# Linear attention with W_out in one stage, memory attention with the router in another, and every mixing projection as three rounded products

**Profile.** How to read it: one execution, slowest core, us unless ns; L and a number is a source line. 1 busy time by engine, 2 the same in 40 slices (tenths; PEclk the granted TensorE clock), 3 DMA queues, 4 the chain that set the end, 5 groups by cost and what they waited for, 6 DMA issues and landing times.

```text
span 10281.8 us, 143834 instructions
## 1 busy us (share of the span) xinstructions
PE 9336.2 (91%) x42608; PEld 6906.8 (67%) x42609; DVE 7181.0 (70%) x11627; ACT 5016.0 (49%) x7553; POOL 750.3 (7%) x624
## 2 busy tenths in 40 slices
PE   6989989976658999966999999999999999999996
PEld 5768868865324555544777777777777777777774
DVE  4444545548425665537888888888888888888885
ACT  1213346651101111112666666666666666666664
POOL 0100000011000000000000000000000000000001
PEclk9999999988779999968999999999999999999998
DMA  7321134333431211111234333333333343333333
GB/s 278 135 81 73 73 114 124 125 112 113 137 134 61 68 65 63 58 44 67 84 120 140 103 122 102 103 119 120 104 122 102 120 139 104 128 95 121 102 120 88
DMA packets 286131, 1101.36 MB, mean 107 GB/s; under 512 B 42900, under 2 KB 53255, under 8 KB 246119
## 3 DMA queue, kind: packets, MB, share of 16 engines
q1 hardware_dynamic: 177606, 756.89, 20.3%
q0 software_dynamic: 54576, 196.54, 8.6%
q10 hardware_dynamic: 53872, 147.02, 4.0%
HBM read 2722.46 MB, written 288.92 MB: 293 GB/s over the span
## 4 chain that ended last, share of the span: by engine, by line
PE 52%; DMA 1%; issue 0%; ACT 0%; POOLq 0%; DVE 0%; POOL 0%; ACTq 0%; DVEq 0%
PE ex_hps L2806 24%; PE ex_yps L2806 16%; PE ex_hps L2818 10%; PE ex_tps L2794 3%; DMA out<-ex_y,ex_to 1%; DMA ex_xg<-x_rows,ex_idx 0%; ACT ex_to L2644 0%; DMA ex_gt<-slot_gates 0%; POOLq L2444 0%; DVE ex_y L2754 0%; ACT ex_xT_hi L2655 0%; POOL ex_tbl L2569 0%; POOLq L2599 0%; POOLq L2586 0%; ACTq L2644 0%
## 5 line engine op out<-in xcount | busy, mean ns | idle before, releaser
L2714 DVE TENSOR_TENSOR ex_w_lo<-ex_w,ex_w_hi 128x1024 fp32r<-128x1024 f32 x1800 | 2078.2, 1217 | 37.7 <-ACT ex_w_hi L2631 26.9
L2631 ACT ACTIVATE ex_w_hi<-ex_w 128x1024 fp32r<-128x1024 f32 x1800 | 1841.6, 1054 | 291.3 <-PE ex_hps L2806 249.1
L2721 DVE TENSOR_TENSOR ex_w_lo<-ex_w,ex_w_hi 128x1024 fp32r<-128x1024 f32 x1192 | 1432.0, 1222 | 95.1 <-ACT ex_w_hi L2639 14.8
L2639 ACT ACTIVATE ex_w_hi<-ex_w 128x1024 fp32r<-128x1024 f32 x1192 | 1266.7, 1063 | 333.3 <-PE ex_hps L2806 226.4
L2806 PE MATMUL ex_hps<-ex_w_hi,ex_xT_hi 128*128 128x512 f32 x3600 | 1123.2, 393 | 0.0
L2806 PE MATMUL ex_hps<-ex_w_lo,ex_xT_hi 128*128 128x512 f32 x3600 | 1111.8, 390 | 0.0
L2806 PE MATMUL ex_hps<-ex_w_hi,ex_xT_lo 128*128 128x512 f32 x3600 | 1108.9, 389 | 0.0
L2818 PE MATMUL ex_hps<-ex_w,ex_xT 128*128 128x512 f32 x2400 | 1056.0, 593 | 2.1 <-ACT ex_xT_hi L2655 1.6
L2818 PEld LDWEIGHTS ex_hps<-ex_w,ex_xT 128*128 128x128 f32 x2400 | 455.4, 190 | 518.0 <-issue 504.7
L2806 PEld LDWEIGHTS ex_hps<-ex_w_hi,ex_xT_lo 128*128 128x128 f32 x3600 | 675.7, 188 | 144.3
L2806 PEld LDWEIGHTS ex_hps<-ex_w_lo,ex_xT_hi 128*128 128x128 f32 x3600 | 675.6, 188 | 142.7
(11 more groups left out here) (426 smaller groups left out, 13573.7 us busy)
## 6 DMA issues: line engine op xcount, KB each, us to landing
ex_w<-in_exp_w SPq DMA_DIRECT2D x648, 2048.0 KB
ex_w<-in_exp_w SPq DMA_DIRECT2D x644, 1024.0 KB
ex_b<-in_exp_b SPq DMA_DIRECT2D x162, 1024.0 KB
ex_b<-in_exp_b SPq DMA_DIRECT2D x161, 512.0 KB
dl_qkv<-z_rows SPq DMA_DIRECT2D x96, 512.0 KB
p_x<-in_x_prompt SPq DMA_DIRECT2D x64, 512.0 KB
out<-in_cache_swa_k SPq DMA_DIRECT2D x8, 4080.0 KB
out<-in_cache_swa_v SPq DMA_DIRECT2D x8, 4080.0 KB
```

The costliest lines, as they stand in the source:

```text
L2631: act.activation(w_hi[:, u % RING, :], unit1(u), ACT.Copy).then_inc(u1_hi, 1)
L2639: act.activation(w_hi[:, (U1 + k) % RING, :], w2_sb[:, k, :], ACT.Copy).then_inc(u2_hi, 1)
L2714: dve.tensor_tensor(w_lo[:, u % RING, :], unit1(u), w_hi[:, u % RING, :], ALU.subtract).then_inc(u1_lo, 1)
L2721: dve.tensor_tensor(w_lo[:, (U1 + k) % RING, :], w2_sb[:, k, :], w_hi[:, (U1 + k) % RING, :], ALU.subtract).then_inc(u2_lo, 1)
```

**Starting point.**

| quantity | value |
|---|---|
| time, median of 3 runs | 10282.6 us (10282.38 to 10283.13) |
| the profiled execution | 10283.43 us, span 10281.8 us |
| TensorE matmul busy | 9336.2 us (91%) |
| VectorE busy | 7181.0 us (70%) |
| ScalarE busy | 5016.0 us (49%) |
| GpSimd busy | 750.3 us (7%) |
| granted TensorE clock, mean | 0.956 |

**Computes.**

```python
def combine_groups(outs, lses):
    w = jax.nn.softmax(jnp.stack(lses), axis=0)
    return jnp.sum(w[..., None] * jnp.stack(outs), axis=0)

def gla(q, k, v, log_a, s0):
    bsz, length, heads, dk = q.shape
    chunk = math.gcd(length, GLA_CHUNK)
    nc = length // chunk


    causal = jnp.tril(jnp.ones((chunk, chunk), dtype=bool))

    def step(state, inp):
        qc, kc, vc, gc = inp
        b = jnp.cumsum(gc, axis=2)
        o_inter = jnp.einsum('bhck,bhkv->bhcv', qc * jnp.exp(b), state)
        rel = jnp.where(causal[:, :, None], b[:, :, :, None, :] - b[:, :, None, :, :], -jnp.inf)
        att = jnp.einsum('bhtk,bhsk,bhtsk->bhts', qc, kc, jnp.exp(rel))
        o = o_inter + jnp.einsum('bhts,bhsv->bhtv', att, vc)
        b_last = b[:, :, -1:, :]
        new_state = jnp.exp(b_last[:, :, 0, :])[..., None] * state + jnp.einsum(
            'bhsk,bhsv->bhkv', kc * jnp.exp(b_last - b), vc)
        return new_state, o

    s_fin, o = lax.scan(step, s0.astype(jnp.float32), (chunks(q), chunks(k), chunks(v), chunks(log_a)))
    o = o.transpose(1, 0, 3, 2, 4).reshape(bsz, length, heads, v.shape[-1])
    return o.astype(v.dtype), s_fin.astype(s0.dtype)

def mix_out(x, o_a, o_b, br, p):
    lead = x.shape[:-1]
    o_b = rmsnorm(o_b, p['gla_out_g']).reshape(*lead, B_V_WIDTH) * jax.nn.silu(br)
    o = jnp.concatenate([o_a.reshape(*lead, A_WIDTH), o_b], axis=-1)
    return x + o @ p['w_out']

def memory_and_moe(h, mk, mv, p):
    lead = h.shape[:-1]
    hn = rmsnorm(h, p['norm2'])
    q = rmsnorm((hn @ p['mem_w_q']).reshape(*lead, MEM_HEADS, MEM_HEAD_DIM), p['mem_q_g'])
    s = jnp.einsum('blhd,bmhd->bhlm', q, mk, preferred_element_type=jnp.float32) * (MEM_HEAD_DIM ** -0.5)
    pr = jax.nn.softmax(s, axis=-1)
    o = jnp.einsum('bhlm,bmhd->blhd', pr, mv.astype(jnp.float32)).astype(h.dtype)
    h = h + o.reshape(*lead, MEM_WIDTH) @ p['mem_w_o']
    return h + moe(rmsnorm(h, p['norm3']), p)
```

**Change tried.** In `project` the rounding of the weights moves from VectorE alone to ScalarE (hi) and VectorE (lo), raw weights get three buffers for two, and the first rows of x are loaded first, the cache copies one pair of tiles later. `gla` becomes `gla_mix`: it also combines the groups, multiplies by W_out and adds x, and stores h; the scaling of the state moves to ScalarE, the norm gain into W_out. `attend_route` reads h and keeps memory attention and router. W_out, W_q and W_mo are held as hi and lo parts and multiplied as three fp32r products for each fp32 one. The cached keys and values of the first four samples are loaded ahead, in four buffers. The queries' gain moves into the keys.

```diff
-        w_raw = ph.sb("w_raw", [P, 2, KD, CH])
+        w_raw = ph.sb("w_raw", [P, 3, KD, CH])
...
+            def round_weights(c, lo, n):
+                act.wait_ge(w_loaded[c % 3], 16 * (c // 3 + 1))
+                for k in range(KD):
+                    act.activation(w_hi[:, k, lo:lo + n], w_raw[:, c % 3, k, 0:n], ACT.Copy, scale=g1c[:, k:k + 1]
+                                   ).then_inc(w_rounded, 1)
...
             chunks = weight_chunks()
-            for chunk in chunks[0:2]:
+            for chunk in chunks[0:3]:
                 load_weights(*chunk)
             norm_x(at(act, 0))
             take_x(at(act, 0))
-            for chunk in chunks[2:]:
-                act.wait_ge(w_split, chunk[0] - 1)
-                load_weights(*chunk)
-            step = step_b if part else step_a
-            all_steps(act, NT, step, lambda t: step(t, False))
+            act.wait_ge(g_in, 16)
+            if part:
+                round_weights(*chunks[0])
+                act.wait_ge(w_split, 1)
+                load_weights(*chunks[3])
+            for chunk in chunks[part:part + 2]:
+                round_weights(*chunk)
+            norm_x(at(act, 1))
+            round_weights(*chunks[part + 2])
+            steps(act, step_b if part else step_a)
...
+            def split_weights(c, lo, n):
+                for k in range(KD):
+                    dve.wait_ge(w_rounded, KD * c + k + 1)
+                    ins = dve.scalar_tensor_tensor(w_lo[:, k, lo:lo + n], w_raw[:, c % 3, k, 0:n], g1c[:, k:k + 1],
+                                                   w_hi[:, k, lo:lo + n], ALU.mult, ALU.subtract)
+                ins.then_inc(w_split, 1)
...
-def gla(nc, Z, out_g, state0, OB, new_prompt, new_sample):
+def gla_mix(nc, Z, out_g, state0, U, OAS, x_prompt, x_sample, w_out, H, new_prompt, new_sample):
...
+        u = ph.sb("u", [P, 2, 3, UW])
+        wt = ph.sb("wt", [P, 8, AH])
+        cat = ph.sb("cat", [P, 2, D])
+        catT_hi, catT_lo = ph.sb("catT_hi", [P, KD, P], F32R), ph.sb("catT_lo", [P, KD, P], F32R)
+        h = ph.sb("h", [P, 2, D])
+        w_raw = ph.sb("w_raw", [P, 2, D])
+        w_hi, w_lo = ph.sb("w_hi", [P, KD, D], F32R), ph.sb("w_lo", [P, KD, D], F32R)
...
+            def scale_state(t):
+                act.wait_ge(b_exp, t.now)
+                act.wait_ge(st_ready, t.back1)
+                act.wait_ge(o_ready, t.back1)
+                for j in range(NP):
+                    ins = act.activation(sc[:, j, :], st[:, j, :], ACT.Copy, scale=ec[:, t.p, j, 0:1])
+                ins.then_inc(sc_ready, 1)
+
+            def scale_update(t):
+                act.wait_ge(d_ready, t.now)
+                act.wait_ge(st_ready, t.back1)
+                for j in range(NP):
+                    ins = act.activation(dm[:, j, :], do_ps[:, j * VW:(j + 1) * VW], ACT.Copy,
+                                         scale=ec[:, t.p, j, 2:3])
+                ins.then_inc(dm_ready, 1)
...
+            def take_cat(m):
+                act.wait_ge(cat_turned, m.now)
+                act.wait_ge(y_ready[1], m.back1)
+                for j in range(2):
+                    act.activation(catT_hi[:, 4 * j:4 * j + 4, :], t_ps[j][:, :].rearrange("p (k r) -> p k r", r=P),
+                                   ACT.Copy).then_inc(cat_hi[j], 1)
...
+            def update_state(t):
+                dve.wait_ge(dm_ready, t.now)
+                dve.wait_ge(sc_ready, t.now)
+                for j in range(NP):
+                    for e in range(2):
+                        k, v = slice(e * BK, (e + 1) * BK), slice(e * BV, (e + 1) * BV)
+                        ins = dve.scalar_tensor_tensor(st[k, j, v], st[k, j, v], ec[k, t.p, j, 1:2], dm[k, j, v],
+                                                       ALU.mult, ALU.add)
+                ins.then_inc(st_ready, 1)
...
-                dve.tensor_tensor(o1[0:n, :].rearrange("p (h v) -> p h v", v=BV),
-                                  o_ps[t.p][0:n, :].rearrange("p (h v) -> p h v", v=BV), across(ors[0:n, :], BV), ALU.mult)
-                dve.drain()
-                dve.wait_ge(gr_ready, t.now)
-                dve.wait_ge(o_stored[t.p], t.dma)
-                dve.tensor_tensor(ob[0:n, t.p, :], o1[0:n, :], gr[0:n, t.p, :], ALU.mult).then_inc(ob_ready, 1)
+                dve.wait_ge(zb_loaded[t.p], t.dma)
+                dve.wait_ge(cat_turned, t.back2)
+                for i in range(BH):
+                    ins = dve.scalar_tensor_tensor(cat[0:n, t.p, AW + i * BV:AW + (i + 1) * BV],
+                                                   do_ps[0:n, i * BV:(i + 1) * BV], ors[0:n, i:i + 1],
+                                                   zb[0:n, t.p, CR + i * BV:CR + (i + 1) * BV], ALU.mult, ALU.mult)
+                ins.then_inc(ob_ready, 1)
+
+            def take_cat(m):
+                for j in range(2):
+                    dve.wait_ge(cat_hi[j], m.now)
+                    ins = dve.tensor_tensor(catT_lo[:, 4 * j:4 * j + 4, :],
+                                            t_ps[j][:, :].rearrange("p (k r) -> p k r", r=P),
+                                            catT_hi[:, 4 * j:4 * j + 4, :], ALU.subtract)
+                ins.then_inc(catT_ready, 1)
+
+            def add_x(m, j):
+                dve.wait_ge(x_loaded[m.p], m.dma)
+                dve.wait_ge(y_ready[j], m.now)
+                dve.tensor_tensor(h[:, m.p, j * HD:(j + 1) * HD], y_ps[j][:, :], h[:, m.p, j * HD:(j + 1) * HD],
+                                  ALU.add).then_inc(h_added[j], 1)
...
+            def mix_groups(t):
+                p = t.p
+                for g in range(3):
+                    v = u[:, p, g, 0:AW].rearrange("p (h d) -> p h d", d=AD)
+                    dve.tensor_tensor(v, v, across(wt[:, 1 + g, :], AD), ALU.mult)
+                dve.drain()
+                dve.wait_ge(cat_turned, t.back2)
+                dve.tensor_tensor(cat[:, p, 0:AW], u[:, p, 0, 0:AW], u[:, p, 1, 0:AW], ALU.add)
+                dve.drain()
+                dve.tensor_tensor(cat[:, p, 0:AW], cat[:, p, 0:AW], u[:, p, 2, 0:AW], ALU.add).then_inc(mixed, 1)
 
             def step(t):
+                if number(t) not in (0, 1):
+                    add_x(t.prev.prev, 1)
+                if number(t) != 0:
+                    take_cat(t.prev)
                 if is_sample(t):
-                    outputs(t.prev, P)
-                    dve.drain()
                     sample(t)
                     return
-                e = ec[:, t.p, :, :]
-                dve.wait_ge(b_exp, t.now)
-                dve.wait_ge(o_ready, t.back1)
-                dve.tensor_tensor(sc[:, :, :], st[:, :, :], e[:, :, 0:1].to_broadcast([P, NP, VW]), ALU.mult
-                                  ).then_inc(sc_ready, 1)
                 mask_att(t, P, tri[:, :])
+                update_state(t)
                 scale_qk(t.next)
-                dve.wait_ge(d_ready, t.now)
-                dve.tensor_tensor(dm[:, :, :], d_ps[:, :].rearrange("p (j v) -> p j v", j=NP),
-                                  halves[:, :, :, :].rearrange("p j e v -> p j (e v)"), ALU.mult)
-                dve.drain()
-                dve.tensor_tensor(dm[:, :, :], dm[:, :, :], e[:, :, 2:3].to_broadcast([P, NP, VW]), ALU.mult)
-                for j in range(NP):
-                    if j == 0:
-                        dve.drain()
-                    ins = dve.scalar_tensor_tensor(st[:, j, :], st[:, j, :], e[:, j, 1:2], dm[:, j, :],
-                                                   ALU.mult, ALU.add)
-                ins.then_inc(st_ready, 1)
+                if not is_sample(t.next):
+                    group_weights(t.next)
+                outputs(t, P)
                 if number(t) != 0:
-                    outputs(t.prev, P)
-                dve.drain()
+                    add_x(t.prev, 0)
+                if not is_sample(t.next):
+                    mix_groups(t.next)
...
+            def project(m, j, ks):
+                if ks[0] == 0:
+                    pe.wait_ge(catT_ready, m.now)
+                    pe.wait_ge(h_added[j], m.back1)
+                for k in ks:
+                    for i, (w, c) in enumerate(((w_hi, catT_hi), (w_lo, catT_hi), (w_hi, catT_lo))):
+                        ins = pe.matmul(y_ps[j][:, :], c[:, k, :], w[:, k, j * HD:(j + 1) * HD],
+                                        start=(k == 0 and i == 0), stop=(k == KD - 1 and i == 2))
+                if ks[-1] == KD - 1:
+                    ins.then_inc(y_ready[j], 1)
...
+                m = t.prev
                 sums(t.next)
...
+                update(t)
                 scores(t, P)
...
+                if number(t) != 0:
+                    project(m, 0, (0, 1, 2, 3))
+                output(t)
+                if number(t) != 0:
+                    project(m, 0, (4, 5, 6, 7))
                 turn_qk(t.next)
+                if number(t) != 0:
+                    project(m, 1, tuple(range(KD)))
+                turn_cat(t)
...
```

(166 more changed lines are left out.)

945 lines of the change are left out of this document (458 added, 487 removed).

**Outcome.** Faster: a run takes 5.0% less time than it did.

The changed kernel takes 9764.0 us (median of 4 runs, 9761.56 to 9766.06) against 10282.5 us, the median of 4 runs of the kernel before (10281.87 to 10283.13): ratio 0.9496, 95% interval 0.9479 to 0.9512. That is 518 us less. The profiled execution has a span of 9764.5 us.

The account below looks back on a forecast made before the run. The prediction took the old mixing stage to be bound by TensorE's matmul stream. First stage +307 us, second stage -715 and some 55 back in the projection made -463 in all: 9820 us, range 9700 to 9940.

Parts of the forecast that it names:

- The old mixing stage is bound by the matmul stream, and W_out's 14 us come off it: Old mixing stage: 42.7 us a tile, TensorE busy 1243 of 1366 us; moving W_out takes 14.0 us off each tile.
- The memory stage, 22.5 us a tile forecast: New memory stage: a tile falls to 22.5 us, losing W_out 14.0, projections 3.3 and 1.5, transposes about 1.
- nearly bound by VectorE as well: New memory stage: at 22.5 us a tile, VectorE would nearly be a limit too.
- The whole term: Memory stage in all: 59 + 1366 + 150 = 1575 us before, 45 + 32 x 22.5 + 95 = 860 after, -715.
- The linear-attention stage with W_out, 18.5 us a tile forecast: First stage: 18.5 us a tile, W_out filling TensorE's idle time; 697 us with weights and samples against 390, +307.
- The rounded products: W_out, query projection and W_mo: a rounded product costs 0.23 us, so 48 take 10.9 us and 24 take 5.5.
- The projection, 55 us forecast: Input projection: TensorE is idle 89 us in its first half; earlier weights give back some 55 us over both halves.
- The samples at the stage's end, 55 us forecast: End of the memory stage: preloaded caches take load waits out of the 150 us, leaving 95.
- The slow end that the prediction named: Both stages: VectorE and TensorE chains don't overlap, 16 + 17 and 18 + 20 us a tile, about 10,750 us; slower 0.02.

**Why the prediction was right, and where its steps were wrong.**

The forecast was 9820 us, 463 us faster than before, within 9700 to 9940; the kernel takes 9764.0, 518 us faster.

**The main cause.** The old mixing stage did W_out, memory attention and router, and two limits lay close together in it. One was TensorE's stream of matmuls: 40.9 us a tile, with TensorE busy 92% of the time. The other was a loop in which TensorE and VectorE wait for each other's results. The change takes work from both at once, W_out's products (14 us a tile) from TensorE and the combination of the three groups (6.1 us) from VectorE, and puts it into the linear-attention stage, where TensorE had been busy 228 of 390 us. Measured on the old stage, 1642.7 us with the memory keys ahead of it: leaving out three quarters of W_out's products gave 1683.6 us, leaving out the combination 1635.6, leaving out both 1427.1. In the changed kernel, putting the combination's work back into VectorE's queue took the memory stage from 919.2 to 1158.0 us. So what left both engines is a main part of the fall, and in the old order neither part pays without the other. It is not all of it, as the old order with both left out stands at 1427.1 us and the new stage at 919.2. The memory stage fell by 723.5 us, of which 594.7 lie in 31 tiles, 70.2 ahead of them and 58.6 in the samples at the end; the linear-attention stage grew by 249.2, the projection's start gave 45.7, and the rest moved by under 4 us.

**"The old mixing stage is bound by the matmul stream, and W_out's 14 us come off it": incomplete as a mechanism, though the sum held.** The first half held: with the combination left out and all of W_out kept, a tile still took 40.9 us. The second half does not hold by itself. With a quarter of W_out left the kernel took 10323.7 us, no faster than before, and a tile took 43.6 us. In the tile looked at, TensorE waited 7.75 us for VectorE, and its granted clock was 0.85 for 1.00. By an estimate from busy shares and tile lengths, some 4.7 of the 10.3 us taken out came back as slower instructions and 8.3 as waits; at full clock the loop would be about 39 us long. The sum came out because the combination, which the prediction counted only as a cost of the linear-attention stage, left VectorE in the same step.

**The memory stage, 22.5 us a tile forecast: 21.4 measured, and "nearly bound by VectorE as well" held.** VectorE is busy 405.6 of 650 us there, yet the combination's 6.1 us, put back, cost 7.1 a tile. The whole term was -715 us, the stages' difference is -723.5. That it came so close is in part luck. The start was read as 42.7 us a tile, the stage's window over 32 tiles, while the tiles follow each other at 40.9. The query projection was priced from one tile where it took 8.73 us, while in most it takes 7.13, so rounding takes some 1.6 us off it and not 3.3. These two errors cancel each other, and TensorE's idle time, which fell from 3.1 to 1.1 us a tile, was in no term.

**The linear-attention stage with W_out, 18.5 us a tile forecast: 16.65 measured. This term is the miss of 56 us.** 1.85 us over 32 tiles are 59 us. The forecast's own terms for TensorE, 5 us of its own, 1 of transposes and 10.9 of W_out, add up to 16.9 and were right; the 1.6 us on top were allowed for waits, and there are none, as TensorE is busy in all of 490.00 us. VectorE was put at 16 us a tile and is busy 404.68 us in 490, 13.8 a tile. The stage grew by 249.2 us, not 307. W_out added little to it: three quarters of its products left out again saved only 22.4 us. TensorE then waits 4 to 5 us a tile, and its clock falls from 1.00 to 0.76, so the small saving is partly the clock's doing.

**The rounded products: the price per product was right, the share small.** With plain fp32 products in both new stages the kernel took 9890.5 us, 126 above the changed one, so of the 518 us 126 come back without rounding. The Trainium skill ("FP8 and Floating Point Precision", TensorE Precision Notes) says that a true fp32 product is four passes through the array; the trace agrees: W_out's 16 plain products of 128x512 took 13.97 us, 0.87 each, and a rounded one takes 0.23, about a quarter.

**The projection, 55 us forecast: 45.7, the right sign and too large. The samples at the stage's end, 55 us forecast because preloading takes away load waits: the end fell by 58.6, but loading them late again gives back only 33.** The size held there, the reason covers a little over half: late loading brings waits of 5 us at five of eight sequences. What took away the rest was not run.

**The slow end that the prediction named did not come.** It put VectorE's and TensorE's chains one behind the other, 71 us for the two tiles together "against some 52". By the forecast's own terms that should have been against 41 (18.5 and 22.5); the traces show 16.65 and 21.4, 38 in all.

**What stays open.** The old stage with a quarter of W_out and no combination stands at 1427 us, the new one at 919. Of these 508 us, rounding is 40 and the early samples 31 by their own runs, and the last four W_out products (3.67 us a tile) are 120 at most, by an estimate that takes all their time as saved. The remaining 317 or so lie in the x rows' addition and W_out's transposes and copies, which also left, in VectorE's chains of small operations for the norms, two a tile where there were three, in the scaling and two copies given to ScalarE, in the start and end of the stage and in the new order of the engines. They were not separated. The traces narrow them down: 418 of the 508 us lie in the 31 tiles. There TensorE was busy 29.0 us and idle 6.1 of 35.1, and is busy 20.4 and idle 1.1 of 21.4, so about 5 us a tile are waits that went. The run with the combination put back shows only that the new order does not free VectorE's work from the loop. No run put W_out's products back into the new memory stage.

**What to carry to other kernels.**

A share of 92% busy does not show that an engine is the only limit. Before its work is moved or shortened, look how long the loop of hand-overs with the next engine is; here the stream was 40.9 us and the loop about 39 by estimate, and cheapening either one was worth nothing. Look at the clock too, as an engine that starts to wait may be granted less of it. The Trainium skill ("Perfetto Trace Analysis", Identifying the Most-Contended Engine) warns that the matmul busy share is no good measure of how close TensorE is to its roofline and takes the weight loads' share as one of two better ones. The trace agrees in part: that share was 697 of 1366 us (51%) in the old stage, where there was much to gain, for 84% and 80% in the two new ones. But with plain fp32 products in the new linear-attention stage it was 281 of 496 us (57%), with TensorE busy in all of them, so here it also follows the kind of product. Move a block with all its parts, the matmuls and the vector work that feeds them, and put it where the other stage's TensorE is waiting: there 36 rounded products a tile, left out again, gave back 0.7 us.

**What the runs showed of the hardware.**

Less work did not make TensorE faster. With three quarters of W_out left out, the granted clock fell from 1.00 to 0.85 in the same stretch of the old mixing stage and from 1.00 to 0.76 in the new linear-attention stage. Right behind a wait of 7.75 us eight transposes took 1.97 us for 1.09 and the router's product 3.46 us for 1.87, close to twice as long, which is the lower of the clock's two levels (1.2 GHz for 2.4). By estimate this cost about 4.7 us a tile in the old stage, and without it the tile would have been shorter than before, some 39 us for 40.9; so it is a large part of why the old kernel became 41 us slower with less to do. The Trainium skill ("TensorE: Matmul & The Clock Gate", Part 1) says that "the default state is throttled, and activity releases the throttle"; the trace agrees.
